# Half of the rank look-ups inside the last heads, gathered work moved, one gate store split, one tile turned earlier

### Which function is being tuned?

```python
def peer(h, w_pq, sub_keys, expert_u, expert_v):
    ...
    qh = (t @ w_pq).reshape(T, PEER_HEADS, 2, D_HALF).astype(jnp.float32)
    scores = jnp.einsum('thpd,hpkd->thpk', qh, sub_keys.astype(jnp.float32))
    s_top, i_top = lax.top_k(scores, PEER_TOPK)
    cand = s_top[:, :, 0, :, None] + s_top[:, :, 1, None, :]
    cand_idx = i_top[:, :, 0, :, None] * N_KEYS + i_top[:, :, 1, None, :]
    best, pos = lax.top_k(cand.reshape(T, PEER_HEADS, -1), PEER_TOPK)
    idx = jnp.take_along_axis(cand_idx.reshape(T, PEER_HEADS, -1), pos, axis=-1)
    gate = jax.nn.softmax(best, axis=-1).astype(h.dtype)
    ...
        act = jax.nn.gelu(jnp.einsum('td,thkd->thk', tb, expert_u[ib]))
        return jnp.einsum('thk,thkd->td', gb * act, expert_v[ib])
```

### What does the change do?

- Of the twelve units, the six of the first four heads are done while heads 4 to 7 go on: GpSimd compares by a subtraction and a test for zero, multiplies, and VectorE reduces two units in each of the heads 5, 6 and 7. Two rows of scratch memory, one of them that of `v_s[0]`, hold them; the load of `v_s[0]` therefore waits for the first chosen tile.
- `EARLY` counts end at 78 instead of 70; four new points stand ahead of heads 0 to 3, and the operations of `m{t}a` stand ahead of the output tile's first half.
- The exponential of the gates is read at step 16 of the late tile's queries instead of 8, and ScalarE's part of the gathered work gets four points among the query groups.
- The last of seven gate stores is split, and the load of the first gates goes between its parts.
- The third tile is turned between the two halves of the fourth tile's output; the queries wait only for the first half until the second group.

```diff
--- before.py
+++ after.py
@@ -67,15 +67,16 @@
 EARLY_AT = (6, 16)
 BY_SCALAR = (3, 2, 3, 2)
 WHOLE = 1
-TURNED_AT, COPIED_AT, EXP_AT = 13, 14, 8
+TURNED_AT, COPIED_AT, EXP_AT = 13, 14, 16
+GELU_AT = (2, 5, 7, 9)
 HEAVY = (30, 32, 34, 36)
 SHALLOW, DEEP = 4, 8
 
-LABELS = ("p0", "p1", "p2", "p3", "g0", "g1", "g2", "c0", "c1", "c2", "m0a", "m0b", "m1a", "m1b", "m2a", "m2b", "m3a", "m3b", "n")
+LABELS = ("p0", "p1", "p2", "p3", "g0", "g1", "g2", "c0", "c1", "c2", "m0a", "m0b", "m1a", "m1b", "m2a", "m2b", "m3a", "m3b", "n", "h0", "h1", "h2", "h3")
 EARLY = [dict(zip(LABELS, counts)) for counts in (
-    (0, 4, 9, 14, 17, 20, 26, 32, 38, 39, 39, 42, 45, 49, 52, 56, 59, 63, 70),
-    (4, 8, 12, 16, 19, 21, 27, 32, 38, 39, 39, 42, 45, 49, 52, 56, 59, 63, 70))]
-QE = EARLY[0]["n"]
+    (0, 4, 9, 13, 15, 18, 25, 31, 32, 36, 36, 39, 42, 45, 48, 51, 54, 58, 63, 69, 72, 75, 78),
+    (4, 8, 12, 16, 18, 20, 26, 31, 32, 36, 36, 39, 42, 45, 48, 51, 54, 58, 63, 69, 72, 75, 78))]
+QE = EARLY[0]["h3"]
 
 
 def up_to(n, share):
@@ -302,6 +303,7 @@
         choice_t, idx_a = view(VS + 3 * ND, 2, 3 * P), view(VS + 5 * ND, 1, P, dt=U32)
         pos_a, rank_u, col_u = [view(QK + n * ND, DENSE, P, dt=U32) for n in range(3)]
         rankf_a, colf_a = [view(QK + n * ND, DENSE, P) for n in (3, 4)]
+        eq_h = [view(HN, D), view(UA + 1920, D)]
         rank_a = [ps[:, 2 + n, 0:ND].rearrange("p (t s) -> p t s", s=P) for n in range(2)]
         sc_3 = view(QK + 2048, 2 * PH, N_KEYS)
         row_3, row_p = view(WV, D), view(WV + D, D)
@@ -500,6 +502,9 @@
             s_b7 = sem("pair_scores_shifted")
             s_e7 = sem("pair_exponentials")
             s_ch = sem("dense_tiles_chosen")
+            s_rh = sem("first_heads_ranked")
+            s_hr = sem("first_heads_resolved")
+            s_er = sem("first_heads_compared")
             s_ft = sem("choices_transposed")
             s_ce = sem("choices_copied")
             s_oh = sem("vector_one_hots")
@@ -508,6 +513,7 @@
             s_f = sem("gates_formed")
             s_fe = sem("gates_evacuated")
             s_gst = [sem(f"gates_stored_{n}") for n in range(2)]
+            s_gsq = sem("first_steps_gates_stored")
             s_us = [sem(f"u_stream_{n}") for n in range(2)]
             s_vs = [sem(f"v_stream_{n}") for n in range(2)]
             s_gs = [sem(f"gate_stream_{n}") for n in range(2)]
@@ -676,6 +682,19 @@
                         sp.dma_start(gate_dram[:, :, QUAD * KEPT * b:QUAD * KEPT * (b + 1)].rearrange("q p t -> p q t"),
                                      gate_s[b % 2].rearrange("p (q s) t -> p q (s t)", s=QUAD)).then_inc(s_gst[b % 2], 16)
 
+                    def store_and_load_first(b):
+
+                        sp.wait_ge(s_fe, BY_BLOCK * (b + 1))
+                        for n, at in ((0, slice(0, 2)), (1, slice(2, N_KEYS // QUAD))):
+                            if n == 1:
+                                for m in range(2):
+                                    sp.wait_ge(s_gst[m], 16 * len(range(m, BLOCKS - 2, 2)))
+                                sp.wait_ge(s_gsq, 16)
+                                gate_quad(sp, 0, 0)
+                            sp.dma_start(gate_dram[at, :, QUAD * KEPT * b:QUAD * KEPT * (b + 1)].rearrange("q p t -> p q t"),
+                                         gate_s[b % 2][:, QUAD * at.start:QUAD * at.stop, :].rearrange("p (q s) t -> p q (s t)", s=QUAD)
+                                         ).then_inc(s_gst[b % 2] if n else s_gsq, 16)
+
                     def scores_of(j, par, past):
 
                         sp.wait_ge(s_a, past)
@@ -693,14 +712,15 @@
                     u0()
                     u1()
                     v1()
+                    sp.wait_ge(s_ch, 1)
                     v0()
-                    for b in range(BLOCKS - 1):
+                    for b in range(BLOCKS - 2):
                         store(b)
                         if b in (1, 3):
                             scores_of(2 + b // 2, b // 2, 1 + b // 2)
+                    store_and_load_first(BLOCKS - 2)
                     for n in range(2):
                         sp.wait_ge(s_gst[n], 16 * len(range(n, BLOCKS - 1, 2)))
-                    gate_quad(sp, 0, 0)
                     sp.wait_ge(s_f, GROUPS)
                     sp.wait_ge(s_rk, 2)
                     gate_quad(sp, 1, 1)
@@ -1161,9 +1181,9 @@
                         if t == 0:
                             project(3, 3, O_BANKS)
                         mixed(t, 1, og)
-                    for half in range(2):
-                        out(ST - 1, half)
+                    out(ST - 1, 0)
                     norm2_transposes(ST - 2, 2)
+                    out(ST - 1, 1)
 
                     def natural_rows(n):
 
@@ -1176,13 +1196,15 @@
                             last = pe.transpose(pair(3)[0:at.stop - at.start, k * P:(k + 1) * P], (h_l[:, k, :] if n == 0 else h_d[:, k, at]), ident[:, :])
                         last.then_inc(s_back, 1)
 
-                    pe.wait_ge(s_t5, 2 * ST)
+                    pe.wait_ge(s_t5, 2 * ST - 1)
                     pe.wait_ge(s_ua, 2 * ST)
                     pe.wait_ge(s_ha, 4 * DENSE)
                     pe.wait_ge(s_hb, 4 * DENSE)
                     for g in range(2 * PH + 1):
                         if g < 2 * PH:
                             w = weights("q_s", g // 2)
+                            if g == 1:
+                                pe.wait_ge(s_t5, 2 * ST)
                             if g >= 2:
                                 pe.wait_ge(s_qe, g - 1)
                             for k in range(KD):
@@ -1603,6 +1625,8 @@
                     norm2_rows(LATE)
                     early("n")
                     for g in range(2 * PH):
+                        if g in GELU_AT:
+                            early(f"h{GELU_AT.index(g)}")
                         act.wait_ge(s_q, g + 1)
                         if g >= 2:
                             act.wait_ge(s_s, g - 1)
@@ -2079,10 +2103,10 @@
                                                   ranks[x][:, s, half * 64:half * 64 + 64].unsqueeze(2).broadcast_to([P, 64, TOPK]),
                                                   iota16.unsqueeze(1).broadcast_to([P, 64, TOPK]), ALU.is_equal), done)
 
-                    def resolve(u, eq, keys, multiplied):
+                    def resolve(u, eq, keys, multiplied, count):
 
                         s, half, x = u // 4, u // 2 % 2, u % 2
-                        dve.wait_ge(multiplied, u + 1)
+                        dve.wait_ge(multiplied, count)
                         lane.do(dve.tensor_reduce(keys[x][:, s, half * 64:half * 64 + 64], by_ranks(eq), AX.X, ALU.add))
                         lane.settle()
 
@@ -2150,7 +2174,7 @@
                         if u == 3:
                             mod_columns(6)
                         if u >= 1 and u < 5:
-                            resolve(u - 1, eq_c[(u - 1) % 2], (i1_c, i2_c), s_pmc)
+                            resolve(u - 1, eq_c[(u - 1) % 2], (i1_c, i2_c), s_pmc, u)
                     softmax(gate_c, s_ca, ca("pair_exponentials"))
                     expert_rows(i1_c[:, 0, :], i2_c[:, 0, :], idx_c[:, 0, :], colf_c[:, 0, :])
 
@@ -2371,9 +2395,9 @@
                     dve.wait_ge(s_grl, 16)
                     for t in range(ST):
                         heads(t, 0)
+                        early(f"m{t}a")
                         if t >= 1:
                             out(t - 1, 0)
-                        early(f"m{t}a")
                         heads(t, 1)
                         lane.settle()
                         for h in range(HEADS):
@@ -2400,16 +2424,28 @@
                             reciprocal2(t - 1)
                         early(f"m{t}b")
                     out(LATE, 0)
+                    scale2(ST - 2)
                     out(LATE, 1)
                     squares(LATE)
-                    scale2(ST - 2)
                     reciprocal2(LATE)
                     early("n")
                     lane.settle()
+
+                    def keys_as_floats(half):
+
+                        at = slice(PH * half, PH * (half + 1))
+                        lane.do(dve.tensor_copy(top_ifa[:, :, at, :], top_ia[:, :, at, :]))
+
+                    def ranks_of_half(half, ranks):
+
+                        at = slice(64 * half, 64 * half + 64)
+                        ranks_of_slots(pos_a[:, :, at], rank_u[:, :, at], col_u[:, :, at], rankf_a[:, :, at], colf_a[:, :, at], ranks)
 
                     for h in range(PH):
                         src = lambda x, t: bank(2 + (2 * h + x) % 4, t * P, (t + 1) * P)
                         dst = lambda x, t: cut_a[:, x, t * P:(t + 1) * P]
+                        if h < PH // 2:
+                            early(f"h{h}")
                         dve.wait_ge(s_s, 2 * h + 2)
                         first_max(h, top_va, src)
                         cut_first(h, top_va, src, dst)
@@ -2421,20 +2457,28 @@
```

(49 more changed lines are left out.)

### Where does the old version spend its time?

How to read it: one execution, slowest core, us unless ns; L and a number is a source line. 1 busy time by engine, 2 the same in 40 slices (tenths; PEclk the granted TensorE clock), 3 DMA queues, 4 the chain that set the end, 5 groups by cost and what they waited for, 6 DMA issues and landing times. The chain is left out here.

```text
span 3658.7 us, 46145 instructions
## 1 busy us (share of the span) xinstructions
PE 3475.1 (95%) x15864; PEld 2455.2 (67%) x15864; DVE 2715.2 (74%) x5782; ACT 588.2 (16%) x1239; POOL 1877.3 (51%) x1673
## 2 busy tenths in 40 slices
PE   7899799799999999999989998979999999999998
PEld 4454457677777777777765544668777777777776
DVE  3555778988787677667667877799878776776667
ACT  4212221530000000000032122135000010000001
POOL 0023530876656666655510363168766565665663
PEclk9999899899999999999999999989999999999999
DMA  9687663499999999999976586439999999999997
GB/s 370 234 320 265 244 233 121 143 342 409 409 410 409 409 410 410 409 410 410 404 254 216 164 294 216 147 113 304 410 409 409 410 409 409 410 409 410 410 410 281
DMA packets 447090, 1213.27 MB, mean 332 GB/s; under 512 B 36256, under 2 KB 165328, under 8 KB 446176
## 3 DMA queue, kind: packets, MB, share of 16 engines
q0 software_dynamic: 184320, 671.17, 47.0%
q1 hardware_dynamic: 258048, 535.06, 39.8%
q10 hardware_dynamic: 4576, 5.37, 0.4%
HBM read 1168.26 MB, written 42.55 MB: 331 GB/s over the span
## 5 line engine op out<-in xcount | busy, mean ns | idle before, releaser
L1265 PE MATMUL ps<-arena 128*128 128x320 f32 x4032 | 1130.2, 433 | 7.7 <-DMA arena<-in_peer_ut 5.4
L2626 POOL DMA_INDIRECT arena<-in_peer_u,arena x640 | 798.9, 1248 | 609.9 <-DVE act_c L2165 403.1
L2636 POOL DMA_INDIRECT arena<-in_peer_v,arena x640 | 741.1, 1158 | 500.4 <-DVE arena L2182 367.4
L2182 DVE SCALAR_TENSOR_TENSOR arena<-arena,wact 128x1024 f32<-128x1024 f32 x640 | 829.5, 1296 | 197.3 <-DMA arena<-in_peer_v,arena 178.0
L1265 PEld LDWEIGHTS ps<-arena 128*128 128x128 f32 x4032 | 760.7, 190 | 289.4 <-issue 11.0
L2165 DVE CUSTOM_DVE_ANT_0 arena<-arena 128x1024 f32<-128x1024 f32 x640 | 785.4, 1232 | 194.4 <-DMA arena<-in_peer_u,arena 169.2
L1278 PEld LDWEIGHTS ps<-arena 128*128 128x128 f32 x4096 | 682.0, 191 | 123.3 <-issue 123.3
L1278 PE MATMUL ps<-arena 128*128 128x192 f32 x4096 | 709.6, 327 | 0.0
L1273 PE MATMUL ps<-arena 128*128 128x512 f32 x1024 | 484.2, 595 | 13.5 <-DVE arena L2474 13.3
L1664 ACT ACTIVATE arena<-ps 128x320 f32<-128x320 f32 x256 | 110.7, 435 | 1674.6 <-PE ps L1265 1608.4
L1273 PEld LDWEIGHTS ps<-arena 128*128 128x128 f32 x1024 | 194.2, 190 | 179.5 <-issue 140.7
(11 more groups left out here) (378 smaller groups left out, 2905.3 us busy)
## 6 DMA issues: line engine op xcount, KB each, us to landing
arena<-in_peer_ut SPq DMA_DIRECT2D x256, 512.0 KB
arena<-in_peer_v SPq DMA_DIRECT2D x256, 512.0 KB
arena<-in_w_mod SPq DMA_DIRECT2D x48, 1024.0 KB, 10.9
arena<-in_w_in SPq DMA_DIRECT2D x48, 1024.0 KB, 7.4
arena<-in_peer_wq SPq DMA_DIRECT2D x48, 1024.0 KB, 5.5
expert_gates<-arena SPq DMA_DIRECT2D x14, 2560.0 KB, 10.0
arena<-expert_gates SPq DMA_DIRECT2D x64, 560.0 KB
arena<-in_w_out SPq DMA_DIRECT2D x16, 1024.0 KB, 17.3
```

The costliest lines, as they stand in the source:

```text
L1265: last = pe.matmul(bank(6 + par, 0, NX), u_s[par][:, k, :], h_d[:, k, X0:ND], start=(k == 0), stop=(k == KD - 1))
L2182: dve.scalar_tensor_tensor(out=acc, in0=v_ring[V_PLACE[n]], scalar=wact[:, k:k + 1], in1=acc, op0=ALU.mult, op1=ALU.add).then_inc(s_ax, 1)
L2626: pool.indirect_dma_start(out=u_ring[U_PLACE[n]], out_offset=None, in_=io["peer_u"][:, :], in_offset=bass.IndirectOffsetOnAxis(ap=rows_at( ...
L2636: pool.indirect_dma_start(out=v_ring[V_PLACE[n]], out_offset=None, in_=io["peer_v"][:, :], in_offset=bass.IndirectOffsetOnAxis(ap=rows_at( ...
```

### What were the times without the change?

| what | us |
|---|---|
| median of three runs | 3662.05 |
| the profiled execution's own time | 3660.49 |
| its span | 3658.7 |
| TensorE busy (share of the span) | 3475.1 (95%) |
| VectorE busy | 2715.2 (74%) |
| GpSimd busy | 1877.3 (51%) |
| ScalarE busy | 588.2 (16%) |

### Faster or slower?

Faster: a run takes 1.1% less time than it did.

The changed kernel takes 3618.87 us (median of four runs, 3618.33 to 3622.74) against 3661.78 us for the kernel before on the same chip: a ratio of 0.9888, 95% interval 0.9875 to 0.9900. That is 42.9 us less, where 19 us were forecast. The profiled execution of the changed kernel took 3622.74 us (span 3620.9 us), so the two spans differ by 37.8 us, and that is what the traces can account for.

The account below looks back on a forecast made before the run. TensorE was taken to bound the expert steps, VectorE with GpSimd the stretch ahead. Terms of 12 (choice of experts), 6 (output tiles) and 1 us (steps) summed to 19 us off 3662.05: 3643 us, 8 in 10 between 3630 and 3657.

Parts of the forecast that it names:

- The eight operations taken out of the expert steps: In the expert steps: eight operations fewer shorten the end wait for gathered rows, where TensorE waited 6.5 us; counted 1 us.
- Fewer operations ahead of the tiles: In the output tiles: three fewer gathered operations, some under the 5.0 us tile wait, save about 3 us a layer.
- Six of the twelve multiplications ahead of the last heads' end: In the choice of experts: 14.3 us leave the tail, heads end near 2414.6 instead of 2404.3; about 6 us saved.
- The turned tile: Ahead of the queries: they begin 3.5 us earlier, but the heads then bind; already included, nothing added.
- the split store: At the gate stores: first gates come earlier, the rest of the store later; counted zero.
- The way to the slower side, with units of 8.5 us: In the last heads: slowed GpSimd units end the choice 7 us later a layer, 3670 us; chance of slower 0.09.

### Why was the prediction right about the direction and wrong about the size and its source?

The kernel got 42.9 us faster; 19 us were forecast, with 3630 to 3657 us as the range. The main cause is the new table of when gathered operations are done: put alone into the kernel before, it brings 3662.43 to 3619.24 us, a ratio of 0.9876 (0.9855 to 0.9896), where the whole change has 0.9888 (0.9875 to 0.9900). The forecast had laid 12 of its 19 us on the six rank units moved into the last heads. They brought nothing, so the right direction is owed to terms that it counted small.

The "rank units" are the twelve that turn positions into keys (compare, multiply, reduce). "Gathered operations" are VectorE's dots and additions on rows that GpSimd asks for. The "steps" are the 128 expert steps, the "weighting" is VectorE's multiplication by the gates ahead of each step's value product, the "heads" run from the first query product to the first comparison behind the last head, and the "tail" from there to the first group of gates.

**The eight operations taken out of the expert steps, counted as 1 us.** This is the step that failed most. The kernel before with eight more gathered operations in its heads, so that eight fewer are left for the steps, took 3640.30 us against 3659.63 us; its steps went from 1111.3 and 1111.9 us to 1101.2 and 1099.4 us. Leaving the eight to the steps again in the changed kernel cost 17.8 us by the medians. The forecast sized the term by TensorE's 6.5 us of waits for the weighting and took only a part of it. It overlooked that in the same profile the DMA moves 409 to 410 GB/s nearly all through the steps, until some 60 us before their end, and that each operation needs 128 rows of 4 KB, 0.52 MB: eight of them are 10.2 us at that rate in each layer, an estimate from two numbers of the page of the profile. The steps lost 10.1 and 12.5 us.

VectorE takes gathered operations and the weighting of a step in one order, so when the rows are late, the weighting is late, and TensorE with it. In the 200 us from 3300 us on, VectorE of the kernel before waits 49.5 us for gathered rows and never for TensorE; with eight operations fewer it waits 25.9 us for rows, and its weighting 35.2 us for TensorE. VectorE is busy for only 70 of every 100 us there, so it is the rows that hold it, and not its own work.

The loss can be placed. From the third step to the 80th the value products come 8.62 us apart in every kernel, whatever the count (664.0 us for 77 steps, once 665.1), although the DMA moves its 409 to 410 GB/s: there TensorE sets the pace, while VectorE falls behind unseen. From the 83rd step to the last value product all kernels with 78 operations ahead of the steps take 383.6 or 383.7 us; the kernel before takes 392.9 and 393.7 us, and the others with 70 take 390.2 to 396.5 us. This is 9.3 and 10.1 us of the kernel before's loss, the part that the estimate of 10.2 us is for. The other 0.9 and 2.4 us lie in the first three steps, where TensorE waits for a load of experts, 3.0 us against 2.3 us in the second layer.

The last weighting of the kernel before shows the backlog; these are VectorE's rows there (start us, us, line, what, and in brackets the idle time before):

```profile
3632.80 2.68 DVE L2182 SCALAR_TENSOR_TENSOR arena<-arena,wact 128x1024 f32<-128x1024 f32 x2 [0.46 <-DVE arena L2182]
3635.39 0.44 DVE L2472 TENSOR_TENSOR arena<-arena 128x280 f32<-128x280 f32 x1
3635.75 2.34 DVE L2474 TENSOR_TENSOR arena<-arena 128x40 f32<-128x40 f32 x1
```

L2182 are gathered additions, L2472 and L2474 the weighting of the last step, which waits behind five of them that stand between the last two weightings. TensorE waits 5.2 us for it and then takes up the last step with its clock down, so that the wait costs more than its length (stretches of the kernel before: stretch, its length, busy us of TensorE, weight loads, VectorE, ScalarE and GpSimd, granted clock, DMA share, GB/s):

```profile
3625.00:3635.00 10.00, 8.07 (x39) 6.18 (x37) 8.90 (x9) 1.17 (x1) 0.71 (x1) 1.00 0.80 295
3635.00:3646.00 11.00, 7.21 (x21) 4.88 (x21) 8.66 (x10) 0.81 (x3) 2.40 (x1) 0.69 0.12 48
```

TensorE's recorded waits for the weighting, 6.8 us in the first layer and 6.5 us in the second, are less than the 10.1 and 12.5 us that the eight operations were worth. The Trainium skill, page "Perfetto Trace Analysis", section "Identifying the Most-Contended Engine", warns that the matmul busy share is no good measure of how close TensorE is to roofline. No run here measures that distance; the share read 95% before and 96% after.

**Fewer operations ahead of the tiles, counted as 3 us a layer.** The term looked only at the tiles, and took three operations to have left them, where the table of counts takes two (24 to 22); the three are what is missing ahead of them. The gain sits one stage earlier: with the lower counts alone and still 70 in all, the kernel took 3639.45 us against 3659.63 us, and the stage of the mLSTM's state updates lost 12.6 us in the first layer and 6.0 in the second. In the kernel before, second layer, six gathered operations stand on VectorE between its two groups of state updates, whose starts are 11.2 us apart; in the changed kernel one operation stands there, and they are 4.3 us apart. The mLSTM product waits for the second group. The tiles themselves lost 3.1 and 5.8 us in the changed kernel, near the forecast of 3, but not by the counts: with the counts alone they took 101.6 and 101.9 us, against 101.6 and 99.8 us before. What is left for it is the new order around the tiles, which no run here tried alone.

**Six of the twelve multiplications ahead of the last heads' end, counted as 6 us saved a layer.** The step that failed is the length of GpSimd's chain in the last heads. The tail did lose 14.3 us a layer as forecast (34.6 to 20.3 us). But a unit on GpSimd took 1.93 + 2.77 + 2.36 = 7.1 us and not 6.3, since the test for zero took 2.77 us and not the estimated 1.5, and six units with the pairs between them lie on the path for 45 us, where the forecast had counted 38 us and a delay of about 10 us for the heads. Against the kernel with the new counts alone the heads are 14.6 and 16.2 us longer and the tail 14.4 and 14.2 us shorter: together 0.2 and 2.0 us lost, where 6 us a layer were to be saved. With all twelve rank units put back behind the heads the changed kernel took 3615.56 us, no slower than the 3618.87 with them. The Trainium skill, "GPSIMD Engine Reference", section 4.1 "Engine selection", says that elementwise work with two inputs is about twice as slow on GpSimd as on VectorE, and with one input roughly line-rate. The two-input passes agree, 1.93 and 2.36 us against 1.22 us for VectorE's comparison of the same size; the test with one input does not, with 2.77 us over the same 1024 elements it was the slowest of the three, and the measurement decides.

**The turned tile, taken as absorbed by the heads, and the split store, taken as zero.** The queries begin 1.9 and 3.0 us behind the last output product instead of 5.1, and 0.4 and 0.8 us with the rank units put back, so the earlier turn works. The forecast had it vanish in the heads, and it did not: tiles, turn, heads and tail together are 6.1 and 8.0 us shorter in the changed kernel than with the counts alone. The steps give most of it back, 4.1 and 4.4 us, all at their beginning. In the second layer TensorE waits there 4.1 us for a load of experts and not 2.4, and the sixteen score products behind the wait take 7.30 us and not 4.57, which together is the 4.4 us. Why that load comes later is not shown; it does so too with the rank units put back (4.2 us) and, by less, with the store whole (3.2 us). With the store whole again the kernel took 3612.84 us, ratio 0.9862 (0.9845 to 0.9878): that the split brings anything is not seen, and it may cost a few us. Together the parts beside the counts come to nothing that the times can tell, 0.9888 (0.9875 to 0.9900) with them and 0.9876 (0.9855 to 0.9896) without.

**The way to the slower side, with units of 8.5 us,** did not come: a unit took 7.1 us. By an estimate from its own numbers, 7 us more in each layer, the 43 us of the counts would have outweighed it.

### What carries over to other kernels?

When an engine does background work in one order with the work that feeds the bottleneck, price each background operation by the scarcest thing it uses in that stretch (here 0.52 MB at 410 GB/s), not by the waits that the bottleneck shows. Whether the feeding engine ever waits for the bottleneck tells early if it is ahead or behind. Background work belongs where its engine waits for something else: fifteen operations of 1.2 us in the heads cost the heads nothing beyond 2 us a layer, while the three to six that stood too many by the state updates cost 6 to 13 us. Moving half of a loop to a slower engine to overlap it brought nothing here, since that engine's passes, three for one, became the path; count the length of its new chain, with the pairs that queue behind it, before counting the tail that it shortens.

### What did the runs show of the hardware?

- GpSimd, 128x1024 of float: a two-input subtraction with both inputs broadcast 1.93 us, a multiplication with one broadcast input 2.36 us, an in-place test for equality with a constant 2.77 us. The operation with one input was the slowest.
- TensorE's granted clock after a short wait at the start of the steps: in the kernel with the store whole it showed 0.64 and 0.68 of full speed in the two stretches of 5 us that hold the end of a wait of 3.2 us and what follows it, between the levels of 2.4 and 1.2 GHz, and sixteen score products took 7.64 us; in the kernel with the counts alone it stayed at 1.00 behind a wait of 2.4 us, and the same sixteen took 4.57 us. That is 3.1 of the 3.8 us by which their steps differ in the second layer; the rest is the longer wait. In the same place the kernel before waited 3.0 us and took 6.26 us for them, and the changed kernel 4.1 us and 7.30 us.
- A step of the dense part took 8.62 us of TensorE in every kernel while the DMA moved 409 to 410 GB/s beside it.
- With 70 gathered operations ahead of them the 128 steps took 1107.6 to 1118.8 us, with 78 always 1099.4 to 1104.1 us.
